# Joining the first two weight chunks by k-tile, with zero matmuls ahead of them

## The diff under test

- A buffer of zeros (`warm`) is set by VectorE, and TensorE multiplies it by itself 14 times before it waits for the constants, and 4 times more before the first k-tile.
- x and the first two weight chunks come in five parts by k-tiles (2, 2, 4, 4, 4), each part of x followed by the same k-tiles of both chunks; the gain comes by the queue of ScalarE, and the other small inputs are loaded behind the third and fourth chunk.
- Both chunks are multiplied together, k-tile by k-tile, into two banks of PSUM, with three products each.
- A k-tile of x is turned into one PSUM bank of six, two k-tiles ahead of the products; a_hi and a_lo are read from PSUM, and the copy xT is made by ScalarE for the even k-tiles and by VectorE for the odd ones. The 64 sample rows are padded to 128 with zeros, so that all transposes have the same shape.
- The third and fourth chunk follow directly; the small inputs are transposed after the fourth.
- GpSimd's squares wait until the last part of w_lo and all of xT are done; the triangle mask on `ws` follows behind them rather than in their middle.

```diff
+    warm = sb("warm", [P, T], F32R, where="r_v")
+    X_PARTS = [(0, 2), (2, 2), (4, 4), (8, 4), (12, 4)]
+    W_AFTER = (0, 1, 5, 9, 13)
...
@@ -294,25 +304,12 @@
         def tile(t, k, n=1):
             return t[:, k * T:(k + n) * T] if type(k) is int else t[:, bass.ds(k * T, n * T)]
-        X_UNITS = 3 * (KD // 4)
         MERGED = (4, 9)
         EARLY = 2
-        def x_units(k4, e):
-            return [u for u in range(3 * k4, 3 * k4 + 3) if u % 2 == e] if k4 < KD // 4 else []
-        def wait_x(engine, k4):
-            for e in range(2):
-                engine.wait_ge(x_copied[e], (3 * k4 + 4 - e) // 2)
-        def x_unit(u):
-            k4, i = u // 3, u % 3
-            t0, nt = TT[i]
-            return (xT[:, :].rearrange("p (k t) -> p k t", t=T)[:, 4 * k4:4 * k4 + 4, t0:t0 + nt],
-                    tb[1 + u % 5][:, 0:4 * nt].rearrange("p (k t) -> p k t", k=4))
+        def copied(k):
+            return x_copied[k % 2], k // 2 + 1
         def h_tile(i, lo, hi):
...
@@ -390,22 +391,34 @@
                     raw[:, bass.ds(off, blocks * P)]
                 sp.dma_start(dst.rearrange("p (k c) -> p k c", c=width), src).then_inc(landed[e], 16)
-            load(0, 0, wcols(win_v, U0))
             xp = x_prompt[0].rearrange("(t p) d -> p t d", p=P)
+            def load_x(n):
+                k0, nk = X_PARTS[n]
+                cs = slice(k0 * P, (k0 + nk) * P)
+                sp.dma_start(x_tok[:, 0:2, cs], xp[:, :, cs]).then_inc(x_in[n], 16)
+                sp.dma_start(x_tok[0:TS, 2, cs],
+                             x_sample.rearrange("b t d -> (b t) d")[:, cs]).then_inc(x_in[n], 16)
+            def load_w(n, sem):
+                k0, nk = X_PARTS[n]
+                sp.dma_start(raw[:, 2 * k0 * P:2 * (k0 + nk) * P].rearrange("p (k c) -> p k c", c=2 * P),
+                             win_v[:, k0:k0 + nk, U0 * P:(U0 + 2) * P]).then_inc(sem, 16)
+            for n in range(len(X_PARTS)):
+                load_x(n)
+                load_w(n, (w_in_part + landed)[n])
+            sp.wait_ge(w_hi_done, 3)
+            load(1, 0, wcols(win_v, U0 + 2))
+            sp.wait_ge(w_hi_done, 4)
+            load(1, 1, wcols(win_v, U0 + 3))
             vecs = stage_vecs(sp)
-            next(vecs).then_inc(gain_in, 16)
-            for k4 in range(KD // 4):
-                cs = slice(k4 * 512, (k4 + 1) * 512)
-                sp.dma_start(x_tok[:, 0:2, cs], xp[:, :, cs]).then_inc(x_in[k4], 16)
-                sp.dma_start(x_tok[0:TS, 2, cs],
-                             x_sample.rearrange("b t d -> (b t) d")[:, cs]).then_inc(x_in[k4], 16)
-            load(0, 1, wcols(win_v, U0 + 1))
+            next(vecs)
             for d in vecs:
                 d.then_inc(vecs_in, 16)
             for d in stage(sp):
                 d.then_inc(staged, 16)
-            for e in range(2):
-                load(1, e, wcols(win_v, U0 + 2 + e))
             with sp.Fori(2, NSGU) as q:
                 for e in range(2):
                     load(q, e, wcols(win_v, U0 + 2 * q + e))
@@ -491,8 +504,9 @@
         def _(pe):
             def passes(out, e, k, hi, lo, start, stop, ready_hi=None, ready_lo=None, w=None):
-                s = slice((e * KD + k) * P, (e * KD + k + 1) * P) if w is None else slice(k * P, (k + 1) * P)
-                whi, wlo = w or (w_hi, w_lo)
+                o = (e * KD + k) * P if w is None else (2 * k + e) * P if w == "both" else k * P
+                s = slice(o, o + P)
+                whi, wlo = (w_hi, w_lo) if w in (None, "both") else w
                 hi = h_tile(k, 0, T) if hi is h_hi else tile(hi, k)
                 if ready_hi:
                     pe.wait_ge(*ready_hi)
@@ -564,31 +578,51 @@
                 pe.matmul(tb[5][:, 64 + SEQ:64 + T], ones[:, :], diag[:, 2, P - TS:P],
                           start=True, stop=True).then_inc(spread, 1)
+            def keep_warm(n):
+                for _ in range(n):
+                    pe.matmul(tb[5][:, 0:T], warm[:, 0:P], warm[:, :], start=True, stop=True)
+            pe.wait_ge(warmed, 1)
+            keep_warm(14)
             pe.wait_ge(consts, 1)
-            def turn_x(k4):
-                pe.wait_ge(x_in[k4], 32)
-                for i in range(3):
-                    u = 3 * k4 + i
-                    if u >= 5:
-                        pe.wait_ge(x_copied[(u - 5) % 2], (u - 5) // 2 + 1)
-                    nt = TT[i][1]
-                    for k in range(4):
-                        b = 4 * k4 + k
-                        last = pe.transpose(tb[1 + u % 5][:, k * nt:(k + 1) * nt],
-                                            x_tok[0:nt, i, b * P:(b + 1) * P], ident[0:nt, 0:nt])
-                    last.then_inc(x_turned, 1)
+            def turn_x(k):
+                n = X_PART[k]
+                if k == X_PARTS[n][0]:
+                    pe.wait_ge(x_in[n], 32)
+                if k >= 6:
+                    pe.wait_ge(*copied(k - 6))
+                if k == 0:
+                    pe.wait_ge(x_padded, 1)
+                for t0, nt in TT:
+                    last = pe.transpose(tb[k % 6][:, t0:t0 + P], x_tok[:, t0 // P, k * P:(k + 1) * P],
+                                        ident[:, :])
+                last.then_inc(x_turned, 1)
+            order = range(KD)
             pe.wait_ge(gain_in, 16)
-            pe.transpose(tb[0][:, 0:KD], vec_raw[0:KD, 0, :], ident[0:KD, 0:KD]).then_inc(vecs_t, 1)
-            order = range(KD)
-            turn_x(0)
-            chunk(0, 0, a_hi, a_lo, order, lambda n: (a_hi_done, n + 1), lambda n: (a_lo_done, n + 1),
-                  {n: [lambda k4=k4: turn_x(k4)] for k4, n in ((1, 0), (2, 1), (3, 5))})
+            pe.transpose(mm[1][:, 0:KD], vec_raw[0:KD, 0, :], ident[0:KD, 0:KD]).then_inc(vecs_t, 1)
+            AHEAD = 2
+            for k in range(AHEAD):
+                turn_x(k)
+            pe.wait_ge(vecs_done, 1)
+            keep_warm(4)
+            for k in range(KD):
+                if k + AHEAD < KD:
+                    turn_x(k + AHEAD)
+                if k == 0:
+                    pe.wait_ge(first_lo, 1)
+                elif k == X_PARTS[X_PART[k]][0]:
+                    pe.wait_ge(w_lo_done, X_PART[k])
+                for e in range(2):
+                    last = passes(mm[e][:, 0:T], e, k, a_hi, a_lo, k == 0, k == KD - 1,
+                                  *((a_hi_done, k + 1), (a_lo_done, k + 1)) if e == 0 else (None, None),
+                                  "both")
+                if k in (KD // 2 - 1, KD - 1):
+                    last.then_inc(used, 1)
             def small_inputs():
@@ -598,7 +632,7 @@
                     pe.transpose(tb[0][:, o:o + n], vec_raw[0:n, j, :], ident[0:n, 0:n])
                 pe.wait_ge(staged, 16 * N_STAGED)
                 for e in range(2):
-                    pe.wait_ge(x_copied[e], X_UNITS // 2)
+                    pe.wait_ge(x_copied[e], KD // 2)
                 n = NB * PH
                 for g in range(NPOOL):
                     pe.transpose(tb[1][:, g * n:(g + 1) * n], pool_raw[:, g, :], ident[0:n, 0:n])
@@ -620,9 +654,10 @@
                 pe.matmul(tb[0][0:TS, 0:NSGU * TB], sel[:, :], ws[0:TB, :, 0:TB],
                           start=True, stop=True).then_inc(corner_mm, 1)
+            chunk(1, 0, a_hi, a_lo, order)
+            chunk(1, 1, a_hi, a_lo, order)
             small_inputs()
-            chunk(0, 1, a_hi, a_lo, order, hurry=True)
-            with pe.Fori(1, NSGU // 2) as q:
+            with pe.Fori(2, NSGU // 2) as q:
                 pair(q, a_hi, a_lo, order)
             corners()
             token_sums(0)
@@ -839,6 +874,7 @@
         @block.scalar
         def _(act):
+            act.dma_start(vec_raw[0:KD, 0, :], g_mix_pre[0].rearrange("(j c) -> j c", c=P)).then_inc(gain_in, 16)
             act.preload_act_table(ACT.Sqrt)
             def split_half(c, h, dst, base=0):
@@ -873,32 +909,34 @@
                 dst = r_x if n == 0 else r_v
                 act.activation(dst[:, :], tb[5][:, 64:64 + T], ACT.Copy).then_inc(r_done, 1)
-            split_hi(0, 0)
-            def copy_x(k4):
-                for u in x_units(k4, 0):
-                    act.wait_ge(x_turned, u + 1)
-                    act.activation(*x_unit(u), ACT.Copy).then_inc(x_copied[0], 1)
-            copy_x(0)
+            def split_part(n, done):
+                k0, nk = X_PARTS[n]
+                act.wait_ge((w_in_part + landed)[n], 16)
+                o = slice(2 * k0 * P, 2 * (k0 + nk) * P)
+                act.activation(w_hi[:, o], raw[:, o], ACT.Copy).then_inc(done, 1)
             act.wait_ge(vecs_done, 1)
             for k in range(KD):
-                if k % 4 == 1:
-                    copy_x(k // 4 + 1)
-                if k % 4 == 0:
-                    wait_x(act, k // 4)
-                act.activation(tile(a_hi, k), tile(xT, k), ACT.Copy,
+                act.wait_ge(x_turned, k + 1)
+                act.activation(tile(a_hi, k), tb[k % 6][:, 0:T], ACT.Copy,
```

(78 more changed lines are left out.)

## The computation

```python
h = rmsnorm(x, g_mix_pre)
p = h @ w_in                          # 2048 x 4352: the first product over the tokens
# p is cut into pool | h | bg | cg | u | v, and three mixers run on the parts
mix = jnp.concatenate([ya, yb, yc], axis=-1) @ w_out
x = x + rmsnorm(mix, g_mix_post)
f, new_ffn = conv_ffn(rmsnorm(x, g_ffn_pre), ffn_prev, ffn_up, ffn_conv_w, ffn_conv_b, ffn_down)
x = x + rmsnorm(f, g_ffn_post)        # also returned: the histories and the normalised v rows
```

## Baseline

| | us |
|---|---|
| median of three runs | 1365.1 |
| the profiled execution's own time | 1364.26 |
| its span | 1362.5 |
| TensorE matmul busy in the span | 1331.4 (98%) |
| TensorE matmul busy from 0 to 10 / 10 to 20 / 20 to 30 us | 0.73 / 9.64 / 7.58 |
| granted TensorE clock in those stretches, share of full | 1.00 / 1.00 / 0.88 |
| VectorE / ScalarE / GpSimd busy in the span | 764.9 / 504.3 / 118.2 |
| w_hi of half a chunk on ScalarE, mean over the kernel (L863) | 0.967 |
| w_lo of half a chunk on VectorE, mean over the kernel (L1161) | 1.134 |
| data moved in 0 to 10 / 10 to 20 us, GB/s | 243 / 258 |

### One profiled run, no edit

How to read it: one execution, slowest core, us unless ns; L and a number is a source line. 1 busy time by engine, 2 the same in 40 slices (tenths; PEclk the granted TensorE clock), 3 DMA queues, 4 the chain that set the end, 5 groups by cost and what they waited for, 6 DMA issues and landing times.

```text
span 1362.5 us, 24738 instructions
## 1 busy us (share of the span) xinstructions
PE 1331.4 (98%) x9003; PEld 1319.1 (97%) x9003; DVE 764.9 (56%) x1170; ACT 504.3 (37%) x730; POOL 118.2 (9%) x225
## 2 busy tenths in 40 slices
PE   6999999999989899999999999999999999999997
PEld 5999999999989899999999999999999999999995
DVE  6457755554469655544555554555555455656445
ACT  4333432234454333333333333333333333333653
POOL 4551000000035000000000000000000000000001
PEclk9999999999989999999999999999999999999998
DMA  9645355555553455456555545645544565554453
GB/s 240 171 134 145 106 148 153 154 143 144 149 157 93 135 143 154 126 149 181 141 142 154 144 128 148 181 138 154 154 135 129 149 173 154 154 151 128 122 153 100
DMA packets 379009, 199.57 MB, mean 146 GB/s; under 512 B 3924, under 2 KB 374592, under 8 KB 378968
## 3 DMA queue, kind: packets, MB, share of 16 engines
q1 hardware_dynamic: 378896, 198.83, 52.9%
q0 software_dynamic: 80, 0.31, 0.1%
HBM read 195.68 MB, written 3.56 MB: 146 GB/s over the span
## 4 chain that ended last, share of the span: by engine, by line
PE 93%; DVE 4%; POOL 2%; DMA 0%; ACT 0%; issue 0%; SPq 0%; DVEq 0%; ACTq 0%
PE mm L499 30%; PE mm L503 30%; PE mm L500 30%; POOL xT L1726 1%; DVE a_lo L1210 1%; PE tb L763 1%; DVE y_tok L1610 1%; DMA x_tok<-in_x_sample_dram 0%; PE tb L579 0%; DVE sq L1443 0%; POOL f L1730 0%; DVE w_lo L1149 0%; PE tb L659 0%; PE mm L806 0%; DVE acc L1443 0%
## 5 line engine op out<-in xcount | busy, mean ns | idle before, releaser
L499 PE MATMUL mm<-a_hi,w_hi 128*128 128x320 f32 x1888 | 587.6, 311 | 3.9 <-DVE w_lo L1161 3.9
L503 PE MATMUL mm<-a_lo,w_hi 128*128 128x320 f32 x1888 | 585.6, 310 | 2.8 <-DVE a_lo L1210 2.6
L500 PE MATMUL mm<-a_hi,w_lo 128*128 128x320 f32 x1888 | 584.5, 310 | 0.0
L863 ACT ACTIVATE w_hi<-raw 128x1024 fp32r (+3 forms) x384 | 352.9, 967 | 451.3 <-PE mm L503 436.4
L1161 DVE TENSOR_TENSOR w_lo<-raw,w_hi 128x1024 fp32r<-128x1024 f32 (+1 forms) x380 | 415.3, 1134 | 126.9 <-ACT w_hi L863 126.8
L499 PEld LDWEIGHTS mm<-a_hi,w_hi 128*128 128x128 f32 x1888 | 355.4, 188 | 5.1 <-DVE w_lo L1161 4.1
L503 PEld LDWEIGHTS mm<-a_lo,w_hi 128*128 128x128 f32 x1888 | 355.5, 188 | 4.9 <-DVE a_lo L1210 4.9
L500 PEld LDWEIGHTS mm<-a_hi,w_lo 128*128 128x128 f32 x1888 | 355.5, 188 | 0.3
L503 PE MATMUL mm<-m_lo,w_hi 128*128 128x320 f32 x884 | 273.2, 309 | 0.0
L499 PE MATMUL mm<-h_hi,w_hi 128*128 128x320 f32 x660 | 205.7, 312 | 0.0
L500 PE MATMUL mm<-h_hi,w_lo 128*128 128x320 f32 x660 | 203.9, 309 | 0.0
(11 more groups left out here) (263 smaller groups left out, 904.5 us busy)
## 6 DMA issues: line engine op xcount, KB each, us to landing
raw<-in_ffn_up_dram SPq DMA_DIRECT2D x88, 1024.0 KB, 5.7
raw<-in_ffn_down_dram SPq DMA_DIRECT2D x60, 704.0 KB, 4.8
raw<-in_w_in_dram SPq DMA_DIRECT2D x34, 1024.0 KB, 5.7
raw<-in_w_out_dram SPq DMA_DIRECT2D x16, 1024.0 KB, 6.0
x_tok<-in_x_prompt_dram SPq DMA_DIRECT2D x4, 512.0 KB, 7.1
raw<-in_ffn_down_dram SPq DMA_DIRECT2D x2, 1024.0 KB, 5.1
out_dram<-y_tok SPq DMA_DIRECT2D x8, 256.0 KB
raw<-in_ffn_down_dram SPq DMA_DIRECT2D x1, 768.0 KB, 4.3
```

Source lines behind the costliest of these rows:

```text
L499: pe.matmul(out, whi[:, s], hi, start=start, stop=False)
L500: pe.matmul(out, wlo[:, s], hi, start=False, stop=False)
L503: return pe.matmul(out, whi[:, s], tile(lo, k), start=False, stop=stop)
L863: act.activation(w_hi[:, d:d + half], src, ACT.Copy).then_inc(w_hi_done, 1)
```

## Timing with the edit

About level: a run takes 0.39% more time than it did.

The changed kernel takes 1369.32 us (median of six runs, 1368.7 to 1371.36) against 1364.18 us before in the same comparison: a ratio of 1.0039, 95% interval 1.0029 to 1.0049. It is slower by 5.1 us. The profiled execution took 1371.36 us with a span of 1369.6 us, 2.0 us over the median, and some 1.5 us of that lie behind 75 us; rows are therefore compared only up to 75 us, where the u chunks and the token sums end.

A forecast was written before the change was run, and what follows sets the result against it. Only the start, a chain ahead of dense TensorE work, could pay: its terms sum to 35 us against 37.8 us, a gain of 2.8 us, plus perhaps 0.7 us from a_lo. Predicted 1361.6 us, between 1357.5 and 1365.0.

The forecast's parts named there:

- the waits at the parts' borders: At k-tiles 4, 8 and 12 TensorE waits for a_hi, an xT copy, w_hi and w_lo: about 2.2 us each, 6.6 us.
- 35 us, a gain of 2.8 us: Sum of the start's terms up to the third chunk, set against 37.8 us before the change.
- TensorE at the lower clock: Stalls might lower TensorE's clock; named only as a risk, where with slipping squares as alternative 3 us go.
- the first product: At the start 0.59 MB suffice to begin; the first product was put at 6.7 us.
- the third chunk's split: Waiting for the split for the third chunk was to cost 1 us more.
- only move: Small inputs, about 2.3 us before the second chunk's end at 40.1 us, only change place; the figure to beat is 37.8 us.
- the mask behind GpSimd's squares: Squares at 2.0 us a tile start near 31 us; with the mask they end near 65 us, just where TensorE wants it.
- sixteen k-tiles, if dense: Joint k-tiles of the first two chunks: 0.88 us of products and about 0.35 us of transposes each, 19.7 us.
- wait for x: At the start, waiting for x to arrive costs perhaps 1 us.
- ways to no gain: GpSimd's squares and mask slip, or stalls lower TensorE's clock: 3 us go, time 1365 us or somewhat over.
- The prediction's one price for w_lo: In the border waits at k-tiles 4, 8 and 12, w_lo was priced at 1.1 us.
- the 0.7 us that it was to be worth: Without GpSimd beside it a_lo falls well below 0.88 us, worth perhaps 0.7 us more.

## Afterwards

### Why the prediction was wrong

A gain of 3.5 us was forecast, to 1361.6 us; the change cost 5.1 us. The main cause of the loss is the order in which the new start asks for the weight splits: the part that k-tiles 4, 8 and 12 need is split only behind a_hi of k-tiles 5, 9 and 13, while TensorE turns x only two tiles ahead. With that order alone moved two k-tiles forward the kernel took 1361.26 us, 8.1 us less (7.5 us less when each is held against the kernel before timed beside it), and was faster than before (ratio 0.9986, 0.9977 to 0.9996). The order holds back two engines. TensorE came to the third chunk at 39.79 us, and at 31.45 us with the splits early. GpSimd's squares of x, which wait for the last k-tile, began at 36.3 and 27.9 us, and the triangle mask behind them, which the token sums need, was done at 72.9 and 64.4 us.

The forecast had seen the waits at the parts' borders and priced them at 6.6 us (5.8 measured). The step that failed is what it put at nothing or too low beside them. Its sum for the joint k-tiles, "35 us, a gain of 2.8 us", has no term for TensorE at the lower clock (1.6 us) and terms too small by 1.6 us each for the first product and the third chunk's split; the third chunk began at 39.8 us. Its sentence that the small inputs "only move" leaves out the load that then stands behind them (3.45 us at the fifth chunk), and it had the mask behind GpSimd's squares done near 65 us, where it was done at 72.9. Term by term, in the changed kernel's profile:

| term, us | forecast | measured |
|---|---|---|
| first product | 6.7 | 8.3 |
| sixteen k-tiles, if dense | 19.7 | 19.3 (1.20 each) |
| waits at k-tiles 4, 8, 12 | 6.6 | 5.8 |
| wait for x | 1 | 1.9 |
| TensorE at the lower clock | 0 | 1.6 |
| wait for the third chunk's split | 1 | 2.6 |
| start of the third chunk | 35 | 39.8 |
| fifth chunk: wait, and lower clock behind it | 0 | 1.95 and 1.5 |

The measured terms of the first six rows make 39.5 us. The dense row, forecast and measured alike, counts sixteen turns of x, though three of them, 1.0 us, lie ahead of the first product; so 1.3 us are not assigned. That the restart behind each of the five waits takes them is likely, not shown.

- **The border waits were seen and rightly sized**: 1.95 us each against 2.2 us forecast. What was missed is what follows from them. Behind the waits for x and at k-tile 4 the products came 0.27 us apart instead of 0.15 us for 3.4 us. From the first product of k-tile 4 to the end of the turn of k-tile 9 it took 5.47 us, the same work from k-tile 8 on 3.89 us: 1.6 us lost. With the splits early the granted clock was 1.00 there, and the third chunk started 8.3 us sooner: 5.1 us less of border waits, the 1.6 us at the lower clock, and 1.3 us less of waiting for x. This last part is not the order's doing. The wait for x differs from execution to execution: 0.55 us in this one, 2.09 and 1.80 us in two others with the same early splits (one with the small inputs loaded early, one with fourteen squares left out), and in all three the clock was full from 10 to 30 us. With the late splits it fell even where the wait for x was 0.79 us (granted clock 0.83 from 10 to 20 us, small inputs early). So the lower clock goes with the border wait. The prediction had named a lower clock only among its ways to no gain.
- **The first product** came 1.6 us later than forecast, as the first x was turned at 5.8 us. The zeros are not the reason: without them it came at 8.4 us.
- **Splits beside GpSimd.** The prediction's one price for w_lo was 1.1 us, though it had the squares start near 31 us, beside the third chunk's split. Beside them w_lo took 1.74 us, and the wait was 2.6 us. With the splits early, fourteen squares left out and the other two behind the mask it was 1.65 us, w_lo 1.29 us, and the time 2.6 us less than with the splits early alone. Where GpSimd was idle a_lo took 0.55 us, against 0.88 us before, when it read two tiles in SBUF with the squares beside it. That it would fall was right; which of the two made it fall was not run apart, and no run shows the 0.7 us that it was to be worth. The Trainium skill, GPSIMD Engine Reference, Specifications, says that GpSimd's way to SBUF is shared with VectorE and contended by VectorE instructions with two SBUF inputs. The traces agree: w_lo, with two such inputs, 1.23 us alone and 1.74 us beside the squares.
- **The small inputs don't only move.** SyncE needs 11.7 us to issue them, and the fifth chunk's load stood behind them: TensorE waited 1.95 us at 58.23 us and then lost 1.5 us at the lower clock (twelve products 0.12 us slower each). With all but two squares left out that wait fell to 0.35 us though the load came as late; with the small inputs loaded early it went, but 2.2 us came back at the triangle mask. So neither is its only cause. Nor was it the same in each execution: without the zeros, with the loads in the same order, it was 0.2 us, and TensorE waited 2.0 us for the mask instead.
- **The mask** behind GpSimd's squares, expected near 65 us, was the forecast's strongest way to no gain. It was done at 72.9 us: the squares began at 36.3 instead of 31 us and took 34.8 us, where 2.0 us a tile make 32. TensorE came for it at 74.0 us and did not wait. But only these 1.2 us were to be won at the fifth chunk alone, not its 3.45 us; with the small inputs loaded early the wait at the fifth chunk went, 2.2 us of waiting for the mask came, and the time stayed. TensorE did wait where it came sooner: 1.2 us with the splits early, 2.0 us without the zeros, 2.2 us with the small inputs early.

From 37.8 to 39.8 us, then 1.95 and 1.5 us: these make 5.45 of the 5.63 us by which the token sums ended later in the profiled execution, on TensorE's path. How the 8.1 us that the earlier splits give back divide between the waits and the clock was read from rows, not run apart.

### What to carry to other kernels

When work is joined so that one engine feeds on several splits, write down in program order what each feeding engine does before the piece that is needed next; a piece asked for behind the next tile's work stalls the fed engine once at every border, however idle all engines are. Price a moved block by what then stands behind it in its queue and runs beside it, not by its own length. A queue that is moved to make room in one place must be looked at again when the faster start arrives: loading the small inputs ahead of the third chunk left the time where it was with the late splits (1368.6 against 1369.3 us) and cost 5.8 us with the early ones (1367.0 against 1361.3 us). And where two chains meet, here TensorE's products and GpSimd's squares with the mask, a wait on the longer one is worth no more than its lead over the other.

### What the runs showed of the hardware that was not expected

- A wait of about 2 us can cost nearly as much again afterwards: behind 1.95 us at the fifth chunk the products came 0.27 us apart for about 3 us, and around the wait of 8.74 us, with the small inputs loaded ahead of the third chunk and the splits early, the granted clock was 0.64 from 30 to 40 us and 0.85 from 40 to 50 us. Not each wait did it: the ones at k-tiles 8 and 12, of the same length, were followed by products 0.15 us apart.
- VectorE and GpSimd slow each other: w_lo from 1.23 to 1.74 us, and GpSimd's square in the changed kernel's timeline from 0.72 us between the splits to 1.58 us beside them.
- Eighteen matmuls on zeros, about 4.4 us of TensorE's time ahead of the first k-tile, brought the first transposes from 0.19 to 0.11 us a weight load and left the time where it was (ratios to before 1.0039 with, 1.0032 without, intervals overlapping).
